# Expert 0 in four plain and four split units, and a new order of loads, sums and row additions at the ends of two expert stages

## What was changed

Gate/up units 0 to 3 of expert 0 stay plain fp32; its units 4 to 7 and its four down units are split like those of the other experts. The split of expert 1's first four units moves: on VectorE to behind expert 0's hidden product, on ScalarE to behind the first table load of the expert stage. The counts and the slots of the other experts come after all of expert 0's gate/up units.

At the stages' ends, only one pair of V units is loaded ahead of the read-back of `Y` in layer 0 (four before), and four tiles of `Y` (two before) are read ahead of the wait for the last split. GpSimd adds the `Y` rows of token tiles 2 and 3, VectorE those of tiles 0 and 1, now all before the last one-hot products. The parts of tiles 0 and 1 that come from expert 14 are summed first. V tiles use other PSUM banks.

```diff
-WHOLE = {n for l in (0, 1) for n in [gu0(l, 0) + k for k in range(GU)] + [dn0(l, 0) + k for k in range(DN)]}
+WHOLE = {gu0(l, 0) + k for l in (0, 1) for k in range(GU // 2)}
...
-        VB = ((0, 4, 0, 4), (2, 6, 2, 6))
+        VB = ((0, 4, 2, 0), (6, 4, 2, 6))
...
-        FIRST_SUMS = ((0,), (0, 1, 2, 3))
-        LATER = (((1, 0), (1, 1), (2, 0), (2, 1), (3, 0), (3, 1)), ((1, 1), (2, 1), (3, 1)))
+        FIRST_SUMS = ((0, 1), (0, 1, 2, 3))
... SyncE
-                if layer == 0:
-                    load(0, 0)
-                    load(1, 0)
-                else:
-                    for t in range(NT):
-                        load(0, t)
+                early = [(0, 0), (1, 0), (0, 1), (1, 1)] if layer == 0 else [(0, t) for t in range(NT)]
+                for k, t in early:
+                    load(k, t)
                 sp.wait_ge(lo_ready, LO[MOE[layer] + E * EU - 1])
...
-            for k in range(4):
-                load_pair(V0 + 2 * k, w_dense1[NC // 2 + k, :, :])
+            load_pair(V0, w_dense1[NC // 2, :, :])
             sums(0)
-            for k in range(4, 8):
+            for k in range(1, 8):
                 load_pair(V0 + 2 * k, w_dense1[NC // 2 + k, :, :])
... GpSimd
+                for t in (2, 3):
+                    pool.wait_ge(first_in[t], 16 * (layer + 1))
+                    chain.step(nc.gpsimd.tensor_tensor(X[:, t, :], X[:, t, :], Y[layer][0][t][:, :], ALU.add))
+                    pool.wait_ge(second_in[t], 16 * (layer + 1))
+                    nc.gpsimd.tensor_tensor(X[:, t, :], X[:, t, :], Y[layer][1][t][:, :], ALU.add).then_inc(rows_added, 1)
... VectorE, end of the experts
-                    if layer == 0:
-                        add_rows(0, 0, 0)
-                        add_rows(0, 0, 1)
-                    else:
-                        for t in range(3):
-                            add_rows(1, t, 0)
+                    add_rows(layer, 0, 0)
+                    add_rows(layer, *((0, 1) if layer == 0 else (1, 0)))
                     y_lo(1, slice(0, D), ps[0:T, 2:4, :].rearrange("p b n -> p (b n)"))
+                    add_rows(layer, *((1, 0) if layer == 0 else (0, 1)))
+                    y_lo(2, slice(0, BANK), ps[0:T, 6, :])
+                    add_rows(layer, 1, 1)
+                    y_lo(3, slice(BANK, D), ps[0:T, 7, :])
...
                 x_lo(1)
                 hidden(0)
-                for k in range(4, GU):
+                for k in range(GU):
                     own_lo(gu0(layer, 1) + k)
+                h_lo(0)
                 route_gates(layer)
... VectorE, combine
                 def first(t):
-                    for k in range(2):
-                        if (t, k) in LATER[layer]:
-                            add_rows(layer, t, k)
...
+                    if t >= 2:
+                        dve.wait_ge(rows_added, 2 * layer + t - 1)
...
                     second(0)
+                    own_lo(V0 + 1)
+                    x_lo(0)
                     own_lo(V0 + 2)
-                    x_lo(0)
                     own_lo(V0 + 3)
... TensorE, gate_up_first
                         for h in range(2):
+                            cols = slice(h * F, (h + 1) * F)
+                            if k < GU // 2:
+                                ins = nc.tensor.matmul(ps[0:T, h, :], x0[:, k, 0:T], flat(raw_units(n))[:, cols],
+                                                       start=(k == 0), stop=False)
+                            else:
+                                s = slot_of(n)
+                                ins = passes(ps[0:T, h, :], xgT_hi[:, k, 0:T], xgT_lo[:, k, 0:T], hi[:, s, cols],
+                                             lo[:, s, cols], False, k == GU - 1)
                         ins.then_inc(unit_used, 1)
-                        if k == 4:
-                            counts(layer)
-                            other_ids(layer)
-                        if k == GU - 2:
-                            turn_x(1)
+                    turn_x(1)
+                    counts(layer)
+                    other_ids(layer)
... TensorE, after the experts
-                pe.wait_ge(yl_lo_ready, 3 * layer + 2)
-                sum_half(layer, 0, 0)
-                sum_half(layer, 0, 1, (0,))
                 load = heavy(pe, layer)
-                pe.wait_ge(yl_lo_ready, 3 * layer + 3)
-                sum_half(layer, 0, 1, (1,)).then_inc(sum_ready, 1)
+                pe.wait_ge(yl_lo_ready, 3 * layer + 1)
+                for t in range(2):
+                    for h in range(2):
+                        sum_half(layer, t, h, (0,))
+                for h in range(2):
+                    pe.wait_ge(yl_lo_ready, 3 * layer + 2 + h)
+                    ins = sum_half(layer, 0, h, (1,))
+                ins.then_inc(sum_ready, 1)
```

More of the change, by code:

```diff
@@ L217, in hybrid_decoder @@
         raw_more = [place(f"raw_more{l}", [P, MORE, UN], F32, o) for l, o in ((0, 40 * KB), (1, 64 * KB))]
-        x0 = place("x0", [P, KD, P], F32, 56 * KB)
-        h0 = place("h0", [P, KF, P], F32, 28 * KB)
+        x0 = place("x0", [P, KD // 2, P], F32, 56 * KB)
         rw2 = [place("rw2_0", [P, KD, E], F32, 71 * KB), None]
@@ L295, in hybrid_decoder @@
         Y = [[[place(f"Y{l}_{k}_{t}", [P, D], F32, o * KB) for t, o in enumerate(offs)] for k, offs in enumerate(both)]
-             for l, both in ((0, ((0, 40, 48), (4, 44, 52))), (1, ((48, 52, 56, 60), (64, 68, 72, 76))))]
-        for both in Y[0]:
-            both.append(both[1])
+             for l, both in ((0, ((0, 8, 40, 48), (4, 12, 44, 52))), (1, ((48, 52, 56, 60), (64, 68, 72, 76))))]
         Y_over = [[place(f"Y_over{l}_{t}", [P, D], F32, (o + 4 * t) * KB) for t in range(NT)] for l, o in ((0, 40), (1, 48))]
@@ L386, in hybrid_decoder @@
         hot0_ready = sem("hot0_ready")
+        x0_ready = sem("x0_ready")
         sel_ready = sem("sel_ready")
@@ L418, in hybrid_decoder @@
         sum_taken = sem("sum_taken")
-        rows_freed = sem("rows_freed")
+        rows_added = sem("rows_added")
         rooted = sem("rooted")
@@ L657, in overflow_pool, with overflow_dve @@
             from_turn(1)
-        def overflow_dve(dve, layer, load, add_rows):
+        def overflow_dve(dve, layer, load):
             o = over[layer]
@@ L665, in from_turn @@
                 with dve.If(load > T * turn):
[L666 to L671, removed]
+                    dve.wait_ge(hT_lo_ready, E * (layer + 1))
                     dve.wait_ge(gates_done, layer + 1)
@@ L697, in from_turn @@
                         nc.vector.memset(scr[layer]["most_f"][:, :], 0.0).then_inc(o.added, 1)
-                    for t, k in LATER[layer]:
-                        chain.step(nc.vector.memset(Y[layer][k][t][:, :], 0.0))
                     if turn + 1 < TILES:
@@ L778, in from_turn @@
                     pe.wait_ge(y_copied, STORED * (layer + 1))
-                    pe.wait_ge(hT_lo_ready, (E - 1) * (layer + 1))
+                    pe.wait_ge(hT_lo_ready, E * (layer + 1))
                     expert(turn, 0)
@@ L859, in sums @@
                 wait_rows_out(sp, layer)
-                if layer == 0:
-                    load(0, 0)
-                    load(1, 0)
-                else:
-                    for t in range(NT):
-                        load(0, t)
-                sp.wait_ge(lo_ready, LO[MOE[layer] + E * EU - 1])
-                for t in range(1 - layer, NT):
-                    if layer == 0:
[L869 to L872, removed]
+                early = [(0, 0), (1, 0), (0, 1), (1, 1)] if layer == 0 else [(0, t) for t in range(NT)]
+                for k, t in early:
+                    load(k, t)
+                sp.wait_ge(lo_ready, LO[MOE[layer] + E * EU - 1])
+                for t in range(NT):
+                    for k in range(2):
+                        if (k, t) not in early:
+                            load(k, t)
             experts(0)
-            for k in range(4):
-                load_pair(V0 + 2 * k, w_dense1[NC // 2 + k, :, :])
+            load_pair(V0, w_dense1[NC // 2, :, :])
             sums(0)
-            for k in range(4, 8):
+            for k in range(1, 8):
                 load_pair(V0 + 2 * k, w_dense1[NC // 2 + k, :, :])
@@ L1070, in norm_and_route @@
                     act.dma_start(x_rows[t * P:(t + 1) * P, :], X[:, t, :]).then_inc(xrow_out[t], 16)
-                for k in range(4):
-                    split_hi(act, gu0(layer, 1) + k)
+                for k in range(GU // 2, GU):
+                    split_hi(act, gu0(layer, 0) + k)
             def experts(layer):
@@ L1132, in last_turns @@
                     for h in range(2):
-                        if layer == 0:
-                            for k in ((0, 1), (2,))[h]:
-                                split_hi(act, V0 + k)
+                        if layer == 0 and h == 0:
+                            split_hi(act, V0)
+                            split_hi(act, V0 + 1)
                         if h == 0:
```

(98 more changed lines are left out.)

## What the kernel has to compute

```python
def grouped_moe(x, router_w, router_bias, w_gate, w_up, w_down):
    ...
    y = jnp.zeros_like(xt)
    for e in range(N_EXPERTS):
        h = jax.nn.silu(xt @ w_gate[e]) * (xt @ w_up[e])
        y = y + gates[:, e:e + 1] * (h @ w_down[e])
    return y.reshape(bn, s, d)

for i in range(DEPTH):
    m = short_conv_mixer(...) if i % 2 == 0 else chunked_sgu_mixer(...)
    x = layer_norm(DEEPNORM_ALPHA * x + m, ln_mix_g[i], ln_mix_b[i])
    f = grouped_moe(x, router_w, router_bias, moe_w_gate[i], moe_w_up[i], moe_w_down[i])
    x = layer_norm(DEEPNORM_ALPHA * x + f, ln_ffn_g[i], ln_ffn_b[i])
```

## The kernel as it stood

| | |
|---|---|
| median of 3 runs | 1171.38 us (1170.9 to 1172.08) |
| the profiled execution's time / its span | 1170.55 / 1168.8 us |
| TensorE matmul busy | 1108.4 us (95%) |
| VectorE busy | 836.6 us (72%) |
| ScalarE busy | 642.0 us (55%) |
| GpSimd busy | 89.9 us (8%) |
| DMA mean rate | 253 GB/s; 376 to 406 GB/s in most of the two expert stages |
| the chain that ended last | PE 67%, DMA 16%, VectorE 11%, issue 3%, ScalarE 2% |

### One profiled run, no edit

The page is one execution under the profiler, slowest core; times in us unless marked ns, Lnnn a source line. Parts: engine busy times, 40 slices in busy tenths (PEclk is TensorE's granted clock), DMA queues, the critical chain, the costliest instruction groups (busy, mean ns, idle before and its releaser), DMA issues.

```text
span 1168.8 us, 15317 instructions
## 1 busy us (share of the span) xinstructions
PE 1108.4 (95%) x5406; PEld 869.9 (74%) x5406; DVE 836.6 (72%) x1025; ACT 642.0 (55%) x753; POOL 89.9 (8%) x92
## 2 busy tenths in 40 slices
PE   6999999899999999969899999999989999999992
PEld 5888888467777777747787888888656777777771
DVE  4554466678998988969616455536767898898997
ACT  3422333557788888841417332213537788788861
POOL 2000000101111110100000000000101111111002
PEclk9999999999999999979999999999999999999996
DMA  9824422589999999955313322430478999999971
GB/s 341 364 96 193 144 91 109 193 315 402 390 386 390 378 388 394 394 209 198 113 68 144 108 72 73 162 126 37 159 298 314 406 382 386 388 381 385 386 297 74
DMA packets 51610, 296.00 MB, mean 253 GB/s; under 512 B 8916, under 2 KB 9076, under 8 KB 21984
## 3 DMA queue, kind: packets, MB, share of 16 engines
q1 hardware_dynamic: 36960, 255.87, 56.7%
q10 hardware_dynamic: 6992, 23.71, 5.4%
q0 software_dynamic: 7600, 15.67, 3.9%
HBM read 277.07 MB, written 29.62 MB: 262 GB/s over the span
## 4 chain that ended last, share of the span: by engine, by line
PE 67%; DMA 16%; DVE 11%; issue 3%; ACT 2%; ACTq 0%; SPq 0%; DVEq 0%; POOLq 0%
PE ps L485 19%; PE ps L487 19%; PE ps L486 19%; DMA raw_more<-in_w_moe 12%; DVE lo L481 3%; DVE X L1482 2%; DMA y_rows<-y,odx 1%; PE ps L2011 1%; DMA Y<-y_rows 1%; DVE hot L522 1%; PE ps L2122 1%; PE ps L1813 1%; PE ps L1992 1%; PE ps L1907 1%; DVE stats L1346 1%
## 5 line engine op out<-in xcount | busy, mean ns | idle before, releaser
L481 DVE TENSOR_TENSOR lo<-raw,hi 128x1024 fp32r<-128x1024 f32 x312 | 367.0, 1219 | 93.6 <-ACT hi L470 90.2
L470 ACT ACTIVATE hi<-raw 128x1024 fp32r<-128x1024 f32 x312 | 315.4, 1055 | 128.9 <-PE ps L487 75.5
L485 PE MATMUL ps<-hi,xgT_hi 128*112 128x512 f32 x480 | 189.9, 396 | 0.0
L487 PE MATMUL ps<-hi,xgT_lo 128*112 128x512 f32 x480 | 188.4, 393 | 0.0
L486 PE MATMUL ps<-lo,xgT_hi 128*112 128x512 f32 x480 | 187.6, 391 | 0.0
L481 DVE TENSOR_TENSOR lo<-raw_more,hi 128x1024 fp32r<-128x1024 f32 x128 | 153.2, 1220 | 36.5 <-ACT hi L470 34.5
L470 ACT ACTIVATE hi<-raw_more 128x1024 fp32r<-128x1024 f32 x128 | 132.0, 1056 | 69.3 <-DMA raw_more<-in_w_moe 48.7
L485 PE MATMUL ps<-xT_hi,hi 128*128 128x512 f32 x320 | 127.4, 398 | 10.6 <-DVE lo L481 8.9
L486 PE MATMUL ps<-xT_lo,hi 128*128 128x512 f32 x320 | 125.3, 392 | 0.0
L487 PE MATMUL ps<-xT_hi,lo 128*128 128x512 f32 x320 | 125.1, 391 | 0.0
L487 PEld LDWEIGHTS ps<-hi,xgT_lo 128*112 128x112 f32 x480 | 83.8, 174 | 26.1
(11 more groups left out here) (205 smaller groups left out, 1471.4 us busy)
## 6 DMA issues: line engine op xcount, KB each, us to landing
raw<-in_w_moe SPq DMA_DIRECT2D x128, 1024.0 KB
raw_more<-in_w_moe SPq DMA_DIRECT2D x64, 1024.0 KB, 13.9
raw<-in_w_dense SPq DMA_DIRECT2D x39, 1024.0 KB
y_rows<-X ACTq DMA_DIRECT2D x4, 2048.0 KB, 27.0
Y<-y_rows SPq DMA_DIRECT2D x16, 512.0 KB, 6.6
x_rows<-X ACTq DMA_DIRECT2D x8, 512.0 KB, 2.6
xT_raw<-in_x_t SPq DMA_DIRECT2D x4, 512.0 KB, 6.4
X<-in_x SPq DMA_DIRECT2D x1, 2048.0 KB, 11.2
```

What stands on the lines that cost most here:

```text
L470: nc.scalar.activation(hi[:, s, :], flat(raw_units(n)), ACT.Copy).then_inc(hi_ready, 1)
L481: eng.tensor_tensor(lo[:, s, :], flat(raw_units(n)), hi[:, s, :], ALU.subtract).then_inc(lo_ready, 1)
L485: nc.tensor.matmul(out_, a_hi, b_hi, start=first, stop=False)
L487: return nc.tensor.matmul(out_, a_lo, b_hi, start=False, stop=last)
```

## Forecast, written ahead of the run

The prediction took the chain through Y's read-back and VectorE at both stages' ends, and TensorE and VectorE by turns at the starts. It summed 11 + 4.5 + 1, or 16 us, giving 1155 us (1148 to 1163).

## Timing with the edit

Change in run time: -1.1%.

The changed kernel takes 1157.31 us (median of 4 runs, 1155.31 to 1158.99) against 1171.14 us for the kernel before beside it: the ratio is 0.9886, 95% interval 0.9871 to 0.9901. The profiled execution's span is 1157.3 us (before 1168.8).

What follows compares the result with a forecast made beforehand.

Steps and rivals of the forecast that it cites:

- layer 0's end: End of layer 0's expert stage: about 11 us gained, from read-back and VectorE's additions, after a small loss to GpSimd's additions.
- layer 1's end: End of layer 1: three additions of 1.24 us leave the chain, shorter one-hot sums give about 1 us; 4 to 5 us.
- the starts: Start of each expert stage: expert 2 begins when it did; 1 us from an earlier weight stream in layer 1.
- six additions off VectorE's chain are worth 6 us, GpSimd's price is small: Layer 0's end, before V tile 2: six 1.2 us additions leave, one split enters, 6 us; GpSimd's additions done in time.
- the prediction's way to the other side: VectorE, some 9 us behind at stage starts, delays every expert half a microsecond; GpSimd holds tiles 2, 3: about 1176 us.
- its two terms of 6 us: Layer 0's end: some 6 us from the earlier read-back of Y, 6 more from additions leaving VectorE's chain.
- The read-back of Y: Layer 0's end: 10.35 us behind three more V pairs against 4.24 in layer 1; some 6 us, first sums about 511.
- The eight down units that the prediction gives to expert 15: Layer 0's end: 48 passes every 0.23 us from 495.5 us end near 507, allowing about the read-back's 6 us.
- shorter one-hot sums: Layer 1's end: these give about 1 us of the 4 to 5 us expected there.
- expert 2 begins when it did: Stage starts: eight units give TensorE 3 us a layer, but VectorE has eight more splits of 1.16 us.

## Afterwards

### Why the prediction came near, and which of its steps were wrong

The forecast was 1155 us (1148 to 1163) and the kernel took 1157.31 us against 1171.14: faster, inside the range, 13.8 us where 16 were expected. The total is closer than its terms: layer 0's end was put at 11 us and gave 6.95, layer 1's end at 4 to 5 and gave 1.5, the starts at 1 and gave 5.9 in the same traces, and 3.0 us were lost elsewhere. That errors of both signs nearly cancelled is luck.

**The main cause.** The largest part of the gain is at layer 0's end, where the stretch from expert 15's rows to the turning of the last token tile went from 87.2 to 80.25 us; the starts of the two expert stages gave 2.6 and 3.3 us, and layer 1's end 1.5. Layer 0's largest single piece shown by a run of its own is an order on ScalarE. Before, the copy of tile 2's turned rows stood behind tile 3's square root, the load of the Gelu table (1.28 us) and two V copies, at 556 us, although the rows had been turned by 549.3; TensorE waited 3.4 us for V tile 2 and then ran at a granted clock of 0.81 over 554 to 563 us, for a part of it at the lower level of 1.2 GHz (passes 0.43 instead of 0.23 us apart). The kernel before with that order and the V banks changed alone took 1165.29 us against 1170.19, 4.9 us less, with all loads, sums and additions as they were. The order and the banks were not taken apart, and the order was not put back in the changed kernel.

**The step that failed in layer 0: six additions off VectorE's chain are worth 6 us, GpSimd's price is small.** The rows read were VectorE's, and VectorE's split of tile 2 was taken as late because of the additions. But VectorE's last 3.55 us before that split were a wait for ScalarE's copy. ScalarE had itself waited for VectorE's statistics of tile 3, so the additions did stand in the chain, and what moving them alone is worth under the old order is not shown; with ScalarE's order and the banks changed and all six additions still on VectorE, TensorE's wait was gone. With the four additions of tiles 2 and 3 put back on VectorE in the changed kernel, TensorE did not wait behind its first V product either, the stage got shorter, from 80.25 to 76.67 us, and the kernel took 1155.21 us. GpSimd's additions were in time for their tiles, but three of the four each held a VectorE instruction with two operands in SBUF: an addition, a split and a normalisation step took 2.63, 2.64 and 2.98 us instead of 1.22, 1.22 and 1.28. Two of the six additions, those of tile 1, only moved ahead of the first sum and still stand in the chain there, with 1.22 and 2.64 us. All three held instructions lie ahead of the first V product, and not at tiles 2 and 3, where the prediction's way to the other side had looked for a hold. Without this hold layer 0's end, put at 11 us, gains 87.2 - 76.67 = 10.5, near the forecast in size, though not made up as its two terms of 6 us had it. The Trainium skill's page "SBUF — State Buffer", section "Who interferes with whom", says that a VectorE instruction with two inputs in SBUF contends with a GpSimd instruction that reads SBUF, and that one with at most one such input, outside the 2-port perf modes, does not. The trace agrees: beside the same additions, the sum with PSUM took 1.21 us and the statistics 1.29 us, as without them.

**The read-back of Y: right as a place, too large in size.** Loading three pairs of V units behind it was put at 6 us, bounded by the last down products, with the first sum at 511 instead of 516.7 us. (The eight down units that the prediction gives to expert 15 are four each of experts 14 and 15; their number is right.) The first sum came at 510.6 us, 34.0 instead of 38.6 us behind expert 15's rows, but the place in the queue is only a part of this: with four pairs of V units again ahead of the read-back, layer 0's end grew by 2.4 us, in the changed kernel (1161.15 us) as well as with the additions on VectorE (1156.75 us).

**Layer 1's end: 4 to 5 us expected, 1.5 measured.** Three additions of 1.24 us, 3.7 us together, did leave the chain. But one Y addition ahead of the first sum was held to 2.64 us, and the first sum came 33.5 us behind the last expert's rows, 0.9 us later than before, where shorter one-hot sums were to bring it 1 us forward (with the additions on VectorE it came at 32.0 us); and GpSimd's older additions of the normalisation's offset now fall beside two steps that read two SBUF operands, 1.95 instead of 1.28 us each, 1.3 us together. With tiles 2 and 3 back on VectorE this end is 2.5 us longer still, so here the move to GpSimd gains all the same.

**The stages' starts: 1 us expected, 3 to 6 measured.** The step "expert 2 begins when it did" failed. The units cost about what was said: by the spacing of starts a plain one takes 1.72 us (1.76 in the prediction, which took in the end of the last record) and a split one 1.38 in layer 0. But the hidden product of expert 0 comes 3.7 us earlier behind the first plain product (16.9 us instead of 20.6). Four cheaper units make 1.4 us of this; before, the counts stood between the plain products, where TensorE waited 1.7 us for VectorE and then ran some products 0.85 instead of 0.43 us apart. The longer queue on VectorE, eight splits in 9.08 us and six in 6.88, gives back only part of it: expert 3's rows are turned 52.3 to 52.6 us behind the first plain product in layer 0 and 52.3 to 53.3 in layer 1 in the four profiles with the new starts, against 52.8 to 54.5 and 54.5 to 56.2 us in the three with the old ones. Nor does VectorE then delay every expert, as the prediction's way to the other side had it: from expert 3's rows to expert 15's took 211.88 us in either layer, against 212.34 and 211.99 before. With the old starts put back the kernel took 1160.65 us, 3.3 us more by the medians; its two ends were 0.8 and 1.5 us shorter than the changed kernel's, for a reason that is not shown.

**Open.** Of the 10.5 us that layer 0's end gains without GpSimd's hold, 4.7 are ScalarE's order with the banks, measured in the kernel before, and 2.4 the queue. The other 3.4 us were not taken apart, and the pieces may overlap. They seem to lie ahead of the first sum, where the earlier rows of tile 1, the split sums and the later splits of V act: with four pairs of V units ahead and the additions on VectorE it still came 35.1 us behind expert 15's rows, 3.5 us earlier than before.

### What to carry to other kernels

Before an addition is moved to GpSimd, look at what VectorE runs beside it. Here instructions with two SBUF operands (splits, additions, a step of the normalisation) took 0.7 to 1.7 us longer beside a GpSimd addition, and statistics and sums from PSUM took no longer. So the same move lost 3.6 us at one stage's end and gained 2.5 us at the other. When an engine's instruction is late, read what ended its idle time before counting that engine's own work: here VectorE's last 3.5 us were a wait for a copy that ScalarE had queued behind a root and a table load. And undo two parts one by one and together, as a total that comes out near can be a sum of terms that do not.

### What was not expected

- At layer 0's end GpSimd's additions of 128 x 1024 fp32 values took 2.35 us where no VectorE instruction with two SBUF operands ran as they began, and 3.04 to 3.33 us where one did, so both engines pay: the four lasted 12.1 us.
- What GpSimd's additions hold moves with the load order: with four V pairs ahead, they began 3.8 us later behind expert 15's rows and held other instructions, yet the stage lost nearly the same, 3.7 instead of 3.6 us.
- With the new starts the experts' loop takes the same time in both layers, 211.88 us from expert 3's rows to expert 15's, and VectorE stands idle for 17.6 and 14.5 us of it, so it has made up for its longer queue at the start.
